# Low-rank decay products ahead of the query and key strips, and identity transposes in three pauses of TensorE

## The chip, the cores and the metric

One NeuronCore of a Trainium2 chip runs the kernel, in one launch. The metric is the device time of that core in microseconds; the median of three runs stands for a kernel. TensorE is called PE below, VectorE DVE, ScalarE ACT, GpSimd POOL, SyncE SP.

## The reference, cut to what matters

A two-layer decoder trunk on 512 tokens of 1024 numbers, all in float32:

```python
for layer in range(2):
    hn = rms_norm(h, ln_mix[layer])
    h = h + (gla_mixer, swa_mixer)[layer](hn, ...)
    h = h + peer_ffn(rms_norm(h, ln_ffn[layer]), ...)
```

The mixer of layer 0 is a gated linear attention. It projects `hn` to queries, keys, values, a gate r and 16 low-rank numbers `lr` per token, and computes the decay as

```python
log_a = log_sigmoid(lr @ w_alpha + b_alpha) / 16
```

Queries and keys are multiplied by exponentials of the running sum of `log_a` before they meet. `peer_ffn` picks 16 of 16,384 experts for each of 8 heads of each token, so 128 per token, weighs each by gelu(u[e] . x) times a softmax gate, and adds up v[e].

## The kernel before, in words

The tokens are four blocks of 128, one token to a partition. Layer by layer and block by block this gives eight **stages**. In stage s the chosen experts of block s are gathered and summed, and beside it the mixer, the projections and the expert choice of the next block are computed: the **preparation** of block s+1. The preparation of the very first block has nothing beside it; it runs alone ahead of stage 0 and is called the **opening** here.

**The gathers.** A stage has 128 picks. For pick n, POOL issues one indirect DMA (L666) that fetches 128 rows of 8 KB, u and v of one expert for each token, 1 MB in all, into slot n mod 9 of `ring` (nine slots). DVE forms the dot product (L1093), ACT the gelu (L1358) and the coefficient (L1361), and then one of two engines adds v: for some picks DVE does it (L1084, into `side`), for the others ACT writes a diagonal matrix (L1369, four buffers) and PE multiplies (L1716, into `acc`). The table `VECTOR` says which: in stage 0, of picks 40 to 47 DVE has 40, 42, 44, 46 and PE 41, 43, 45, 47; of picks 48 to 55 PE has 48, 50, 52, 54. Whoever adds v raises the semaphore `used[slot]`, and POOL waits for `used` of pick n-9 before it issues gather n, in order of n. ACT waits, before it writes the diagonal of a PE pick, for the PE pick four turns earlier.

**The beats.** How a preparation is laid among the picks is written out by hand in the table `AT`: for each engine and piece the beat, which is the number of picks served on that engine before the piece is issued (`beside`, L457). Every engine's queue is in order, so a piece that waits holds up the picks behind it. For the second block, prepared in stage 0, the table is `AT["first"]`: on PE `"q0": 37, "q1": 39, "k0": 43, "k1": 46, "v0": 54`, on ACT `"lr": 49`, on DVE `"absx": 54, "qd": 63`. For the third and fourth block it is `AT["gla"]`: on PE `"q0": 12, "q1": 24, "k0": 29, "k1": 38`, on ACT `"lr": 28`, on DVE `"absx": 43, "qd": 53`. In the opening the pieces follow one another with no picks between them. The third kind of preparation, of layer 1, has no decay.

**The pieces of the attention layer on PE** (`gla`, L1524): eight transposes of the normed input (L1426); two strips of query weights (`left`, L1457, 32 instructions each); the low-rank product `lr` (L1531); two strips of key weights (L1457); the second decay product, called alpha (L1540), which waits for ACT's copy of `lr` to SBUF (L1199); four value strips (L1511); scores (L1550), transposes (L1554), four gate strips (L1511), the state products (L1560, L1581, L1586); the transposes of the output, eight again (L1426); four output strips (L1511, called y); the spread of a gain vector (L1658); eight transposes (L1426); and then the query strips of the expert choice (L1478) and the scores over keys (L1494, L1695). A float32 matmul shows as two instructions in the trace, a transpose as one.

**On the other engines.** DVE in the opening first computes rotary angles (L1103 to L1125), for which it waits on the DMA of the positions, and only then adds the bias to alpha (L720) and takes the chain of the decay through ACT's exponentials to `qd` (L739, L740). After the state products it writes the new state (L780), which PE awaits before y (L1668). SP loads nine strips into `resident`, nine more into the ring's slots in the opening, and streams the rest.

**Progress counters.** `said_by(engine, who, prep, event)` makes an engine wait for an event of another; the value comes from the event's place in the list `EVENTS`, so that list must follow the order in which the events are said.

Of the kernel before, what the change touches and what calls it, by code (L numbers as in the profile page):

```python
# [15 lines left out]
P = 128  # L16
# [131 lines left out]
def opening(engine):  # L148
# [22 lines left out]
}  # L171
EVENTS = {
    "gla": {
        "pe": ["hT_a", "hT", "q", "lr", "k", "alpha", "v", "attn", "kfT", "upd", "r", "o", "upd1", "oT_a", "oT", "y"]
              + SELECT["pe"],
        "act": ["sq", "sqrt", "hT_a", "hT", "lr", "exp", "ln", "decay", "v", "kf", "silu", "osq", "osqrt", "oT_a", "oT"]
               + SELECT["act"],
# [70 lines left out]
def build(nc, x, positions, gain_mix, gain_ffn, strips0, strips1, w_lr, w_alpha, b_alpha, gla_gain,  # L248
# [5 lines left out]
    with ExitStack() as ctx:  # L254
# [152 lines left out]
        def said_by(eng, who, prep, event):  # L407
            eng.wait_ge((chosen if event in CHOSEN[who] else said)[who], prep.value(who, event))
# [269 lines left out]
        def _(dve):  # L678
# [34 lines left out]
            def gla(prep, at):  # L713
                step.restart()
                yield from normed(prep, at)
                yield at["absx"]

                said_by(dve, "pe", prep, "alpha")
                for h in range(HEADS_A):
                    step.mark(dve.tensor_scalar(g_b[:, h], ps[:, 5, h * P:(h + 1) * P], balpha[:, h:h + 1], None,  # L720
                                                ALU.add))
                step.settle()
                say(prep, "absx", dve.scalar_tensor_tensor(g_t, g_b, -1.0, g_b, ALU.mult, ALU.max))
                yield at["b"]
                said_by(dve, "act", prep, "ln")
                step(dve.scalar_tensor_tensor(g_b, g_b, 0.0, g_t, ALU.min, ALU.subtract))
                for h in range(HEADS_A):
                    step.mark(dve.tensor_tensor_scan(g_t[:, h], scan_keep[:], g_b[:, h], 0.0, ALU.mult, ALU.add))
                step.settle()
                chunks = g_t.rearrange("p h (c t) -> p (h c) t", c=P // CHUNK)  # L730
                say(prep, "bdiff", dve.tensor_tensor(
                    g_b.rearrange("p h (c t) -> p (h c) t", c=P // CHUNK),
                    chunks[:, :, CHUNK - 1:CHUNK].to_broadcast([P, HEADS_A * P // CHUNK, CHUNK]), chunks,
                    ALU.subtract))
                yield at["qd"]
                said_by(dve, "act", prep, "decay")
                q, k = ps[:, 2, :].rearrange("p (h t) -> p h t", h=HEADS_A), \
                    ps[:, 3, :].rearrange("p (h t) -> p h t", h=HEADS_A)
                step.mark(dve.scalar_tensor_tensor(g_qd, q, DK ** -0.5, g_eb, ALU.mult, ALU.mult))  # L739
                say(prep, "qd", dve.tensor_tensor(g_kinv, k, g_enb, ALU.mult))  # L740
                said_by(dve, "dve", prep, "qd")
                step.settle()
                say(prep, "kf", dve.tensor_tensor(g_kf, k, g_ef, ALU.mult))
                step(dve.memset(attnT, 0.0))
                yield at["mask"]
                said_by(dve, "pe", prep, "attn")
                alone(dve, passed["dve"])
                say(prep, "attn", dve.copy_predicated(
                    attnT, causal[:].bitcast(U32).rearrange("p (o t) -> p o t", o=1).to_broadcast([P, HEADS_A, P]),
                    ps[:, 4, :].rearrange("p (h t) -> p h t", h=HEADS_A)))  # L750
                yield at["state0"]

                said_by(dve, "pe", prep, "upd")
                last = g_eb.rearrange("p h (c t) -> p h c t", c=2)
                for h in range(HEADS_A):
                    i = dve.scalar_tensor_tensor(state1[:, h], state0[:, h], last[:, h, 0, CHUNK - 1:CHUNK],
                                                 two_banks(0, 1)[:, h * DV:(h + 1) * DV], ALU.mult, ALU.add)
                    if h < HEADS_A - 1:
                        step.mark(i)
                say(prep, "state0", i)  # L760
                said_by(dve, "dve", prep, "state0")
                step.settle()
                yield at["state1"]
                said_by(dve, "act", prep, "osq")
                v = variance(prep, HEADS_A, 1.0 / DV, "ovar")
                yield at["o"]
                r = root(prep, HEADS_A, v, "osqrt")
                for h in range(HEADS_A):
                    i = dve.scalar_tensor_tensor(g_o[:, h], two_banks(0, 1)[:, h * DV:(h + 1) * DV], r[:, h:h + 1],
                                                 g_r[:, h], ALU.mult, ALU.mult)  # L770
                    if h % 2 == 0:
                        step.mark(i)
                    else:
                        step.settle()
                        say(prep, ("o_a", "o")[h // 2], i)
                said_by(dve, "dve", prep, "o")

                said_by(dve, "pe", prep, "upd1")
                for h in range(HEADS_A):
                    i = dve.scalar_tensor_tensor(state0[:, h], state1[:, h], last[:, h, 1, CHUNK - 1:CHUNK],  # L780
                                                 two_banks(4, 5)[:, h * DV:(h + 1) * DV], ALU.mult, ALU.add)
                    if h < HEADS_A - 1:
                        step.mark(i)
                say(prep, "state1", i)
                said_by(dve, "dve", prep, "state1")
                step.settle()
                yield from select(prep, at)
# [626 lines left out]
        def _(pe):  # L1414
            def say(ins):
                ins.then_inc(said["pe"], 1)
# [4 lines left out]
            def turn(src, bank=0, ready=None):  # L1421

                for k in range(KT):
                    if ready and k % CUT == 0:
                        said_by(pe, "dve", ready[0], ready[1] + ("_a", "")[k // CUT])
                    i = pe.transpose(ps[:, bank + k // 4, (k % 4) * P:(k % 4 + 1) * P], src[:, k, :], ident[:])  # L1426
                    if ready and k % CUT == CUT - 1:
                        say(i)
                if not ready:
                    say(i)  # L1430

            def strip(prep, n):

                if n < RESIDENT and prep.first:
                    pe.wait_ge(res_loaded[n], 16 * (prep.layer + 1))
                return weight(prep, n)
# [13 lines left out]
            def left(prep, n, bank, side):  # L1450

                w = strip(prep, n)
                for c in range(2):
                    for k in range(KT):
                        if n == 0 and c == 0 and k % CUT == 0:
                            said_by(pe, "act", prep, ("hT_a", "hT")[k // CUT])
                        i = pe.matmul(ps[:, bank, (2 * side + c) * P:(2 * side + c + 1) * P],  # L1457
                                      w[:, k, c * P:(c + 1) * P], actT[:, k, :], start=(k == 0),
                                      stop=(k == KT - 1))
                return i  # L1460
# [63 lines left out]
            def gla(prep, at):  # L1524
                yield from normed(prep, at)
                yield at["q0"]
                left(prep, 0, 2, 0)
                yield at["q1"]
                say(left(prep, 1, 2, 1))
                for k in range(KT):  # L1530
                    i = pe.matmul(ps[0:RANK, 4, 0:P], wlr[:, k, :], actT[:, k, :], start=(k == 0), stop=(k == KT - 1))  # L1531
                say(i)
                yield at["k0"]
                left(prep, 2, 3, 0)
                yield at["k1"]
                say(left(prep, 3, 3, 1))
                said_by(pe, "act", prep, "lr")
                pe.wait_ge(small_loaded, (prep.p + prep.layer * BLOCKS) * 16 + 16)
                for h in range(HEADS_A):
                    i = pe.matmul(ps[:, 5, h * P:(h + 1) * P], walpha[:, h * DK:(h + 1) * DK], lrT[:], start=True,  # L1540
                                  stop=True)
                say(i)
                for n in range(4):
                    yield at[f"v{n}"]
                    i = right(prep, 4 + n, two_banks(0, 1)[:, n * STRIP:(n + 1) * STRIP])
# [42 lines left out]
                say(i)  # L1588
                update(1)
                yield at["oT"]  # L1590
                turn(g_o.rearrange("p h (a t) -> p (h a) t", t=P), 2, (prep, "o"))
                yield from select(prep, at)

# [68 lines left out]
            def select(prep, at):  # L1662
# [12 lines left out]
                say(i)  # L1675
                spread_gain(prep)
                yield at["h2T"]
                turn(h_next.rearrange("p (k t) -> p k t", k=KT), 0, (prep, "h2"))
                for j in range(PARTS):
                    yield at[f"pq{j}"]  # L1680
# [50 lines left out]
            def stage(s, layer, pieces):  # L1731

                pe.wait_ge(acc_taken, s * 2 + 1)
                beside(serve(s, layer), pieces)

            pe.wait_ge(consts_made, N_CONST_MADE)
            pe.wait_ge(consts_loaded, 16 * N_CONST_LOADS)
            rest = gla(Prep("gla", 0), opening("pe"))
# [59 lines left out]
```

## Time and profile before

| | |
|---|---|
| median of 3 runs | 2906.79 us (2900.58 to 2907.41) |
| the profiled execution, its own time | 2907.78 us |
| its span, first to last instruction | 2906.0 us |
| mean granted TensorE clock | 0.921 |
| PE, DVE, POOL, ACT busy | 78%, 75%, 43%, 41% of the span |
| DMA | 1170.26 MB, mean 403 GB/s |

The span is 1.8 us shorter than the profiled execution's own time, which lies 1.0 us above the median. Times in the rows are counted from the start of the span. In a timeline row the first number is the start, the second the length of the merged group, and in brackets stands how long the engine had been idle before it and who ended that. The granted clock is in parts of 2.4 GHz: 1.00 is 2.4 GHz, 0.50 is 1.2 GHz.

### The profile page before, as it was taken

What the parts mean: (1) busy time and instruction counts of PE and PEld (TensorE: products, weight loads), DVE (VectorE), ACT (ScalarE), POOL (GpSimd) and SP (SyncE); (2) the same over time, 40 slices, a digit from 0 to 9 for tenths busy, and PEclk for the clock granted to TensorE, in tenths of its full rate; (3) what the DMA queues carried; (4) which work ended last, traced back from release to release, by engine and by line L of the source; (5) the groups of instructions that cost most, each with busy time, mean ns of one, the idle gap of its engine ahead of it and who ended that gap; (6) DMA issues with size and microseconds to landing.
All of it is one profiled execution on the core that took longest, in us unless ns stands there. A gap on an engine that the chain in (4) does not pass through costs nothing.

```text
span 2906.0 us, 27009 instructions
## 1 busy us (share of the span) xinstructions
PE 2257.9 (78%) x7300; PEld 1200.6 (41%) x7300; DVE 2185.6 (75%) x5166; ACT 1183.3 (41%) x3457; POOL 1263.8 (43%) x1049
## 2 busy tenths in 40 slices
PE   8678777687877877787787878878778777876667
PEld 6535443354423544243343434433444434432222
DVE  2687768875878757796688876988679876887664
ACT  2144324343443433344444463445534453433333
POOL 0155335443454433444434543354434454345555
PEclk9799899999998998899898998999899998998989
DMA  6499999999999999999999999999999999999998
GB/s 270 174 410 421 413 359 420 421 420 413 404 420 422 420 389 415 421 422 421 421 391 416 422 421 421 388 413 421 421 418 398 420 421 420 404 420 422 421 422 351
DMA packets 170816, 1170.26 MB, mean 403 GB/s; under 512 B 19668, under 2 KB 19928, under 8 KB 36136
## 3 DMA queue, kind: packets, MB, share of 16 engines
q0 software_dynamic: 147456, 1073.81, 89.4%
q1 hardware_dynamic: 23208, 94.74, 8.3%
q8 instruction: 57, 0.93, 0.1%
q14 instruction: 95, 0.78, 0.1%
HBM read 1164.28 MB, written 4.19 MB: 402 GB/s over the span
## 4 chain that ended last, share of the span: by engine, by line
DMA 29%; DVE 14%; PE 10%; issue 6%; POOL 3%; ACT 3%; POOLq 0%; DVEq 0%; ACTq 0%
DMA ring<-in_uv,pick 27%; PE acc L1716 5%; DVE ring L1093 5%; POOL ring L666 3%; PE ps L1511 3%; DVE side L1084 1%; DMA xc<-h 1%; DMA stream<-in_strips 1%; ACT diag L1369 1%; DVE arena L968 1%; DVE arena L949 1%; DVE arena L950 1%; ACT coef L1361 1%; DVE arena L1039 1%; DVE arena L1043 1%
## 5 line engine op out<-in xcount | busy, mean ns | idle before, releaser
L666 POOL DMA_INDIRECT ring<-in_uv,pick x1024 | 1259.3, 1230 | 1616.5 <-PE acc L1716 1084.1
L1716 PE MATMUL acc<-ring,diag 128*128 128x512 f32 x2988 | 1523.6, 652 | 474.6 <-ACT diag L1369 474.1
L1093 DVE CUSTOM_DVE_ANT_0 ring<-ring,h_now 128x1024 f32<-128x1024 f32 x1024 | 1236.0, 1223 | 494.5 <-DMA ring<-in_uv,pick 483.2
L1716 PEld LDWEIGHTS acc<-ring,diag 128*128 128x128 f32 x2988 | 576.0, 204 | 1286.0 <-ACT diag L1369 719.4
L1358 ACT ACTIVATE gelu<-dots 128x1 f32<-128x1 f32 x1024 | 206.1, 201 | 1263.2 <-DVE dots L1093 1261.8
L1084 DVE SCALAR_TENSOR_TENSOR side<-ring,coef,side 128x1024 f32<-128x1024 f32 x270 | 346.1, 1282 | 18.9 <-ACT coef L1361 18.9
L1361 ACT ACTIVATE coef<-gate,gelu 128x1 f32<-128x1 f32 x1024 | 301.9, 295 | 33.2
L1369 ACT ACTIVATE diag<-ident,coef 128x128 f32<-128x128 f32 x747 | 300.1, 402 | 28.2 <-PE acc L1716 3.9
L1511 PE MATMUL ps<-resident,actT 128*128 128x256 f32 x896 | 217.5, 399 | 16.5 <-ACT actT L1170 16.5
L1511 PEld LDWEIGHTS ps<-resident,actT 128*128 128x128 f32 x896 | 175.7, 200 | 59.4 <-ACT actT L1170 18.1
L1478 PE MATMUL ps<-actT,stream 128*128 128x128 f32 x960 | 125.6, 292 | 27.4 <-DMA stream<-in_strips 26.6
L1478 PEld LDWEIGHTS ps<-actT,stream 128*128 128x128 f32 x960 | 122.4, 207 | 47.7 <-DMA stream<-in_strips 34.4
L1511 PE MATMUL ps<-stream,actT 128*128 128x256 f32 x336 | 93.9, 433 | 50.6 <-DMA stream<-in_strips 47.8
L1511 PEld LDWEIGHTS ps<-stream,actT 128*128 128x128 f32 x336 | 70.2, 216 | 80.1 <-DMA stream<-in_strips 64.4
L1358 ACT ACT_TABLE_LOAD x77 | 98.8, 1283 | 1.4
L1093 DVE DVE_READ_ACCUMULATOR2_ANT dots<- 128x1 f32 x1024 | 84.3, 82 | 0.0
L1426 PE MATMUL ps<-ident,arena 128*128 128x128 f32 x224 | 41.8, 343 | 41.8 <-DVE arena L711 21.9
L1306 ACT ACTIVATE arena<-ps 128x256 f32<-128x256 f32 x31 | 11.8, 382 | 134.6 <-PE ps L1478 134.6
L1457 PEld LDWEIGHTS ps<-actT,resident 128*128 128x128 f32 x512 | 61.8, 198 | 7.8 <-issue 7.2
L1457 PE MATMUL ps<-actT,resident 128*128 128x128 f32 x512 | 62.0, 282 | 0.5 <-ACT actT L1174 0.5
L1426 PEld LDWEIGHTS ps<-ident,arena 128*128 128x128 f32 x224 | 33.3, 177 | 64.8 <-issue 32.3
L687 DVE TENSOR_SCALAR stat<-stat 128x1 f32<-128x1 f32 (+2 forms) x24 | 3.8, 160 | 55.2 <-ACT actT L1187 27.3
(196 smaller groups left out, 1439.2 us busy)
## 6 DMA issues: line engine op xcount, KB each, us to landing
stream<-in_strips SPq DMA_DIRECT2D x102, 512.0 KB, 9.3
resident<-in_strips SPq DMA_DIRECT2D x18, 1024.0 KB, 12.3
ring<-in_uv,pick POOLq DMA_INDIRECT x1024, 14.9
ring<-in_strips SPq DMA_DIRECT2D x9, 1024.0 KB, 19.7
arena<-in_keys SPq DMA_DIRECT2D x8, 512.0 KB, 7.8
xc<-in_x SPq DMA_DIRECT2D x4, 512.0 KB, 6.2
h<-arena SPq DMA_DIRECT2D x4, 512.0 KB, 11.5
xc<-h SPq DMA_DIRECT2D x4, 512.0 KB, 7.8
```

The source lines that it names most:

```text
L666: pool.indirect_dma_start(ring[:, n % SLOTS, :], None, tables[layer], bass.IndirectOffsetOnAxis(ap=pick[:, col:col + 1], axis=0),).then_in ...
L949: step.mark(dve.max_index(topi[:, v, 0:8], top[:, v, 0:8], score(i)))
L1084: dve.scalar_tensor_tensor(side[:], ring[:, slot, D:2 * D], coef[:, slot:slot + 1], (side if began else xc)[:], ALU.mult, ALU.add).then_in ...
L1093: dve.tensor_tensor_reduce(ring[:, slot, 0:D], ring[:, slot, 0:D], h_now[:], 1.0, 0.0, ALU.mult, ALU.add, dots[:, slot:slot + 1]).then_inc ...
L1358: act.activation(gelu[:, slot:slot + 1], dots[:, slot:slot + 1], ACT.Gelu).then_inc(gelued, 1)
L1361: act.activation(coef[:, slot:slot + 1], gate[:, col:col + 1], ACT.Copy, scale=gelu[:, slot:slot + 1]).then_inc(weighed, 1)
L1369: act.activation(diag[:, turn % 4, :], ident[:], ACT.Copy, scale=coef[:, slot:slot + 1]).then_inc(diag_ready, 1)
L1426: i = pe.transpose(ps[:, bank + k // 4, (k % 4) * P:(k % 4 + 1) * P], src[:, k, :], ident[:])
L1457: i = pe.matmul(ps[:, bank, (2 * side + c) * P:(2 * side + c + 1) * P], w[:, k, c * P:(c + 1) * P], actT[:, k, :], start=(k == 0), stop=(k ...
L1478: i = pe.matmul(ps[:, 2 + c, (j % 2) * P:(j % 2 + 1) * P], w[:, k, c * P:(c + 1) * P], actT[:, k, :], start=(k == 0), stop=(k == KT - 1))
L1511: i = pe.matmul(dst, actT[:, k, :], w[:, k, :], start=(k == 0 and bias is None), stop=(k == KT - 1))
L1716: m = pe.matmul(acc[:, b * 512:(b + 1) * 512], diag[:, turn % 4, :], ring[:, slot, D + b * 512:D + (b + 1) * 512], start=(r == 0 and i == ...
```

## The change

The low-rank product moves ahead of the two query strips, and takes over their wait for the transposed input. The second product, alpha, moves ahead of the two key strips, and with it its wait for ACT's copy. The list of events follows. DVE gets a wait for the key strips before it reads them, which alpha's event had implied before. The table of beats `AT` stays as it is. For the first block alone, PE transposes the identity into a part of `acc` that nothing reads: 46 times at the start, as soon as POOL has made the identity, and ahead of its waits for the other constants; 24 times ahead of the transposes of the attention's output; and 24 times ahead of the transposes of the second normed input.

```diff
L1426 PE MATMUL ps<-ident,arena x8: 272/272/332, 1747.0 to 1748.2; 128*128 128x128 f32 x8
```

## Rows read from the trace of the kernel before

**Rows 1.** The page, parts 2 and 3: DMA share in tenths; queues.

```profile
DMA  6499999999999999999999999999999999999998
...
q0 software_dynamic: 147456, 1073.81, 89.4%
```

**Rows 2.** Timeline of PE, the opening.

```profile
28.55 1.15 PE L1540 MATMUL ps<-lrT,arena 16*128 16x128 f32 x8
...
45.97 1.29 PE L1550 MATMUL ps<-arena 128*128 128x128 f32 x8 [2.26 <-DVE arena L740]
...
74.48 1.97 PE L1426 MATMUL ps<-ident,arena 128*128 128x128 f32 x8 [2.76 <-DVE arena L769]
77.01 16.03 PE L1511 MATMUL ps<-ring,actT 128*128 128x256 f32 x64 [0.56 <-DVE past L780]
...
98.10 1.97 PE L1426 MATMUL ps<-ident,arena 128*128 128x128 f32 x8 [3.15 <-DVE arena L898]
100.00 2.73 PE L1478 MATMUL ps<-actT,ring 128*128 128x128 f32 x16
...
103.61 2.05 PE L1478 MATMUL ps<-actT,ring 128*128 128x128 f32 x16
```

**Rows 3.** Timelines of POOL and DVE, the opening.

```profile
1.25 0.29 POOL L614 TENSOR_SCALAR_AFFINE_SELECT ident<-ident 128x128 f32<-128x128 f32 x1 [0.24 <-POOL ident L613]
...
30.98 0.17 DVE L1104 CAST arena<-arena 128x4 f32<-128x4 int32 x1 [21.71 <-DMA arena<-in_positions]
...
75.30 1.66 DVE L780 SCALAR_TENSOR_TENSOR past<-arena,ps 128x256 f32<-128x256 f32 x4
```

**Rows 4.** Windows: length, PE (x), PEld, DVE, ACT, POOL, clock, DMA share, GB/s.

```profile
77.00:81.00 4.00, 3.99 (x9) 3.20 (x10) 0.00 (x0) 0.81 (x4) 0.00 (x0) 0.50 0.02 5
81.00:93.00 12.00, 12.00 (x57) 10.29 (x55) 0.00 (x0) 0.00 (x0) 0.00 (x0) 1.00 0.00 0
...
98.00:101.50 3.50, 3.40 (x15) 3.11 (x16) 0.70 (x2) 1.20 (x2) 0.00 (x0) 0.51 0.33 136
```

**Rows 5.** Line 1426 from 0 to 100 us: ns min/median/max, first and last.

```profile
L1426 PE MATMUL ps<-ident,arena x24: 421/421/477, 9.0 to 99.6; 128*128 128x128 f32 x24
```

**Rows 6.** Line 1426 from 1700 to 1760 us, same columns.

```profile
L1426 PE MATMUL ps<-ident,arena x8: 272/272/332, 1747.0 to 1748.2; 128*128 128x128 f32 x8
```

**Rows 7.** Timeline of stage 0, picks 41 to 53, all engines.

```profile
240.29 3.73 PE L1457 MATMUL ps<-actT,resident 128*128 128x128 f32 x32
...
243.87 1.88 PE L1716 MATMUL acc<-ring,diag 128*128 128x512 f32 x4
...
246.56 1.57 POOL L666 DMA_INDIRECT ring<-in_uv,pick  x1 [2.12 <-PE acc L1716]
...
254.49 0.25 ACT L1199 ACTIVATE lrT<-ps 16x128 f32<-16x128 f32 x1
...
254.79 1.84 PE L1540 MATMUL ps<-lrT,arena 16*128 16x128 f32 x8 [2.06 <-ACT lrT L1199]
...
264.77 1.22 DVE L1093 CUSTOM_DVE_ANT_0 ring<-ring,h_now 128x1024 f32<-128x1024 f32 x1
```

**Rows 8.** Timeline of stage 1, third block.

```profile
566.74 0.25 ACT L1199 ACTIVATE lrT<-ps 16x128 f32<-16x128 f32 x1
...
569.79 3.73 PE L1457 MATMUL ps<-actT,resident 128*128 128x128 f32 x32
```

**Rows 9.** Timeline of POOL, late in stage 0.

```profile
367.47 0.94 POOL L666 DMA_INDIRECT ring<-in_uv,pick  x1 [9.90 <-PE acc L1716]
```

**Rows 10.** A window around rows 9, columns as in rows 4.

```profile
364.00:368.40 4.40, 4.38 (x16) 2.69 (x14) 1.42 (x4) 0.90 (x3) 0.93 (x1) 0.97 0.63 211
```

**Rows 11.** DMA issues at 246.5, 145 to 147 and 405.9 to 407: us to landing.

```profile
ring<-in_uv,pick POOLq DMA_INDIRECT x1, 15.7
...
ring<-in_uv,pick POOLq DMA_INDIRECT x1, 8.1
...
ring<-in_uv,pick POOLq DMA_INDIRECT x1, 9.6
```

More of the change, by code:

```diff
@@ L173 @@
     "gla": {
-        "pe": ["hT_a", "hT", "q", "lr", "k", "alpha", "v", "attn", "kfT", "upd", "r", "o", "upd1", "oT_a", "oT", "y"]
+        "pe": ["hT_a", "hT", "lr", "q", "alpha", "k", "v", "attn", "kfT", "upd", "r", "o", "upd1", "oT_a", "oT", "y"]
               + SELECT["pe"],
@@ L736, in gla @@
                 said_by(dve, "act", prep, "decay")
+                said_by(dve, "pe", prep, "k")
                 q, k = ps[:, 2, :].rearrange("p (h t) -> p h t", h=HEADS_A), \
@@ L1430, in turn, with stay_awake @@
                     say(i)
+            def stay_awake(prep, count):
+                if prep.first and prep.layer == 0:
+                    for _ in range(count):
+                        pe.transpose(acc[:, 0:P], ident[:], ident[:])
             def strip(prep, n):
@@ L1454, in left @@
                     for k in range(KT):
-                        if n == 0 and c == 0 and k % CUT == 0:
-                            said_by(pe, "act", prep, ("hT_a", "hT")[k // CUT])
                         i = pe.matmul(ps[:, bank, (2 * side + c) * P:(2 * side + c + 1) * P],
@@ L1526, in gla @@
                 yield at["q0"]
+                for k in range(KT):
+                    if k % CUT == 0:
+                        said_by(pe, "act", prep, ("hT_a", "hT")[k // CUT])
+                    i = pe.matmul(ps[0:RANK, 4, 0:P], wlr[:, k, :], actT[:, k, :], start=(k == 0), stop=(k == KT - 1))
+                say(i)
                 left(prep, 0, 2, 0)
@@ L1529, in gla @@
                 say(left(prep, 1, 2, 1))
-                for k in range(KT):
-                    i = pe.matmul(ps[0:RANK, 4, 0:P], wlr[:, k, :], actT[:, k, :], start=(k == 0), stop=(k == KT - 1))
-                say(i)
                 yield at["k0"]
-                left(prep, 2, 3, 0)
-                yield at["k1"]
-                say(left(prep, 3, 3, 1))
                 said_by(pe, "act", prep, "lr")
@@ L1542, in gla @@
                 say(i)
+                left(prep, 2, 3, 0)
+                yield at["k1"]
+                say(left(prep, 3, 3, 1))
                 for n in range(4):
@@ L1590, in gla @@
                 yield at["oT"]
+                stay_awake(prep, 24)
                 turn(g_o.rearrange("p h (a t) -> p (h a) t", t=P), 2, (prep, "o"))
@@ L1677, in select @@
                 yield at["h2T"]
+                stay_awake(prep, 24)
                 turn(h_next.rearrange("p (k t) -> p k t", k=KT), 0, (prep, "h2"))
@@ L1734, in stage @@
                 beside(serve(s, layer), pieces)
+            pe.wait_ge(consts_made, 2)
+            stay_awake(Prep("gla", 0), 46)
             pe.wait_ge(consts_made, N_CONST_MADE)
```

## The prediction

> **What bounds the kernel now.** The page comes first. The DMA row is at nine tenths or more in every slice but the first, and the gathers' queue takes 89.4% of 16 engines' span [rows 1]. From stage 0 on the kernel is one long line of 1 MB gathers, and a change to PE or ACT counts in two cases only: if it moves the first gather, or if it makes the line run dry. So I read the timeline of each engine in the opening, where no gather runs yet, and then stage 0, where the order of pieces on PE changes beside the picks.
>
> In the opening PE works nearly without a break and has three pauses behind its start: 2.26 us ahead of 45.97, where it waits for DVE's decay, 2.76 us ahead of 74.48 and 3.15 us ahead of 98.10 [rows 2]. After the second and third the granted clock is at 0.50, the 1.2 GHz level, for some microseconds: 9 matmuls take 3.99 us between 77 and 81, against 57 in 12.00 us right behind at 1.00; 98.0 to 101.5 has 0.51 [rows 4]. All 24 transposes of the opening took 421 ns or more [rows 5], against 272 ns for those of a later stage at full clock [rows 6], so the very first ones, at 9.0 us, ran at half speed too.
>
> **The change, part by part.**
>
> *The first pause of work, at the start.* The 46 transposes can begin when POOL has made the identity, at 1.25 + 0.29 = 1.5 us [rows 3]. With the clock up, the first block's own transposes and first matmuls would come out about 1 us sooner (8 + 16 instructions, some of them at half the pace now); at half speed throughout, 46 at 1.84/8 = 0.23 us [rows 7] take 10.6 us and delay what stood at 9.0 by up to 3. Neither moves much: PE has 2.26 us to spare at 45.97, and what it waits for there comes from DVE, which had waited for the positions' DMA until 30.98 [rows 3] before it touched alpha. Alpha was ready at 29.7 (28.55 + 1.15, [rows 2]) and will be ready sooner by the time of two key strips, some 7 us, to no use, as DVE's angles come ahead of it. So the new order is worth 0 in the opening, and the start 0; bounds 1 us of loss (late by 3 less 2.26) and no gain. The longer pause at 45.97 can shift the half-speed stretch behind it by at most one such stretch, about 1.7 us either way.
>
> *The output's transposes.* The 24 take 24 x 2.05/16 = 3.1 us at the pace of a full-clock group of 128 columns [rows 2], about the pause of 2.76, so delay is 0 to 0.3 us. The gain of faster transposes does not count, for y starts at 77.01 when DVE has finished the state (75.30 + 1.66 = 76.96, [rows 3]). What counts is the clock: 9 matmuls at 12.00/57 = 0.21 us take 1.9 us where they took 3.99 [rows 4]. Gain 2.0 us.
>
> *The second norm's transposes.* Filling 3.15 us with 3.1 us of work keeps 2.4 GHz. The first group of four comes out sooner by three spacings of 0.1 and 0.15 of its own length (421 less 272 ns [rows 5, 6]), 0.5 us, and the first 16 instructions of the query take 2.05 instead of 2.73 us [rows 2]: 0.7. Gain 1.2 us, and the chain to the first gather follows it. The opening together: 2.0 + 1.2 = 3.2 us sooner; bounds 0 (clock not held) and 4.9 (with the 1.7 above).
>
> *Alpha in stage 0.* The beats are not moved. PE now reaches alpha at beat 43 (k0), but ACT copies `lr` at its own beat 49, behind picks 43 to 48. Already before, with alpha behind k1 at beat 46, PE stood there for 2.06 us and got the copy at 254.49 + 0.25 [rows 7]. ACT's time does not change, as its diagonals for 43, 45, 47 and 48 need only the four buffers freed up to pick 41. So PE stands from about 240.3 to 254.8, 14.5 us instead of 2.06. Queued behind that wait are picks 43 and 45 and both key strips. And POOL's gather 52 waits for pick 43, with 53 and all others behind it in order.
>
> Count from 254.79: alpha takes 1.84 us (half clock) and ends at 256.6. The 32 instructions of k0 take 3.73 us at full clock [rows 7] and twice that at half; with the clock back some 3.4 us after work begins, as between 98.1 and 101.5 [rows 4], 1.6 us at half do the work of 0.8, and k0 ends at 256.6 + 1.6 + 2.9 = 261.1 (bounds 260.3 all full, 264.1 all half). Pick 43 takes 1.88, to 263.0, and POOL issues gather 52 about 0.8 us later (246.56 against 243.87 + 1.88 [rows 7]), at 263.8 instead of 246.56. That is 17 us late, and the ring's reserve is what stands between issue and landing: 15.7 us now, 8.1 and 9.6 us for gathers issued to a dry queue [rows 11]. Gather 53 follows at 263.8 + 1.8 = 265.6, lands at 273.7 to 275.2, and its dot product, at 264.77 before [rows 7], comes then: 8.9 to 10.4 us late. I take 9.7, the middle; with the bounds of k0 it is 8.1 to 13.4. The kernel shows such an event already: POOL waited 9.90 us for a PE pick ahead of 367.47, and in the window around it the DMA share is 0.63, where it is otherwise full [rows 9, 10]. There the lost time was 1.6 us; here the hold is longer. Nothing gives it back, since the line of gathers is full behind it. Picks 45 and 47 are released at 265 and 271 and slots 54 and 56 are not needed before that at 2.6 us a gather (1.05 MB at the page's mean of 403 GB/s), so the line runs dry once.
>
> *The rest, at nothing.* In stages 1 and 2 ACT copies `lr` at beat 28 and alpha stands at 29: the copy at 566.74 comes before PE's k0 at 569.79 [rows 8], and alpha's 1.15 us [rows 2] only change places with the key strips. The low-rank product moves ahead of the query strips, 1.9 us more at one beat and less at another; gathers are issued 15.7 us ahead of landing [rows 11], which covers it, and if it did not each would cost 1.9 us. DVE's new wait for `k` comes at beat 53 or 63 against 38 or 46 on PE, long fulfilled; `absx` on DVE still follows alpha. SP, and POOL otherwise, are passed by nothing.
>
> The sum: -3.2 + 9.7 = +6.5 us. Against the profiled execution (span 2906.0, own time 2907.78) that gives 2914.3; the median of the runs shown lies 1.0 lower, so I say **2913.3 us**, 0.22% slower. About 0.3% (8.7 us) is what a measurement of this kernel can tell from no change.
>
> **The rivals.**
>
> *The clock is not held.* Row first: at 98.10 PE began eight transposes, at 100.00 other matmuls, and the clock rose by 101.5 [rows 2, 4]; against that, after 77.01, with other matmuls only, it rose by 81. So transposes seem to count as work, and the identity's should. The Trainium skill, "TensorE: Matmul & The Clock Gate", Part 4 (PE-mode transpose), says the contrary: the full clock does not engage for transposes, which do not count as busy time in the same way. By that the opening gains nothing, and this rests on one row against it. Then -0 + 9.7, and 0.5 us for transposes that overrun the pauses: +10.2, **2917.0 us**, slower by 0.35%. It decides from the point where the opening's gain is under 1 us. A clock that falls in one pause in spite of the filling gives nearly the same. 0.22.
>
> *A second dry spell.* PE's backlog (k1, 47, 48, 50, 52, then v0 and v1, 7 us) makes POOL wait again before pick 54; price like rows 9 and 10, or up to 4 us: +10, 2917. Against it: by the count above POOL is ahead by several us. 0.08.
>
> *The ring covers the wait.* If the stall of PE were hidden, only the opening would be left: -3.2, **2903.6 us**. It needs PE to release pick 43 before about 254; ACT's copy at 254.49 [rows 7] speaks against it, unless ACT runs ahead in a way that the trace does not show. 0.08.
>
> *Decay sooner in the opening.* If the positions' DMA landed sooner for any reason, the wait of 2.26 us at 45.97 would go as well: +4.2, 2911. 0.04.
>
> **How the numbers follow.** The forecast has 0.58, with a range of its own from 2909 to 2917. The range for 8 in 10 is 2903.5 to 2919: it takes in the rival that hides the wait, the one without a clock, and most of the 13.4 of an all-half-clock k0. Slower by over 0.3%: 0.2 of the forecast's own chance (0.12), most of the first rival (0.17) and of the second (0.06), together 0.35. Faster by over 0.3%: needs more than the opening can give; 0.03. Within: 0.62.
>
> **What would show it.** Right: clock 1.00 from 74 to 81 and 98 to 101; the first gather issued at about 113.4 instead of 116.6; in stage 0 PE idle some 14 us ahead of alpha with ACT's copy as releaser, a POOL wait of over 10 us ahead of the gather behind pick 43, and a DMA share well under 1 in a stretch of some 9 us around 260. Stages 1 and 2 without a wait at alpha. Wrong: a DMA share of 1 through that stretch, or a first gather at 116 still; or a loss in a stage that I costed at nothing.

## The result, and the profile after

The changed kernel takes 2916.27 us in the median of nine runs, the kernel before 2906.79 in the median of nine. The ratio is 1.0032, with a 95% interval of 1.002 to 1.0043, so it is slower by 9.5 us by the medians and by 5.8 to 12.5 us by the interval. The forecast was 2913.3 us, 6.5 us slower. One of the nine runs of each kernel was far slower than its others (10080.12 and 2988.51 us), and the ratio leaves these two out.

The fence under "The change" holds a row of the trace. In code the new order reads, cut to what bears on stage 0:

```diff
                 yield at["k0"]
-                left(prep, 2, 3, 0)
-                yield at["k1"]
-                say(left(prep, 3, 3, 1))
                 said_by(pe, "act", prep, "lr")
...
+                left(prep, 2, 3, 0)
+                yield at["k1"]
+                say(left(prep, 3, 3, 1))
```

First the opening, on PE's timeline after. The columns are as in [rows 2]; line numbers are those of the changed kernel, where the identity transposes are L1437, the other transposes L1427, the two decay products L1535 and L1544, the strips of the output L1516.

```profile
1.60 6.70 PE L1437 MATMUL acc<-ident 128*128 128x128 f32 x46 [1.60 <-POOL ident L614]
9.02 1.06 PE L1427 MATMUL ps<-ident,arena 128*128 128x128 f32 x8 [0.73 <-DVE arena L711]
...
20.23 1.15 PE L1544 MATMUL ps<-lrT,arena 16*128 16x128 f32 x8
...
45.64 2.07 PE L1557 MATMUL ps<-arena 128*128 128x128 f32 x8 [3.09 <-DVE arena L741]
...
71.25 2.84 PE L1437 MATMUL acc<-ident 128*128 128x128 f32 x24
74.08 1.44 PE L1427 MATMUL ps<-ident,arena 128*128 128x128 f32 x8
76.61 14.08 PE L1516 MATMUL ps<-ring,actT 128*128 128x256 f32 x64 [1.09 <-DVE past L781]
...
92.53 2.84 PE L1437 MATMUL acc<-ident 128*128 128x128 f32 x24
95.75 1.31 PE L1427 MATMUL ps<-ident,arena 128*128 128x128 f32 x8 [0.38 <-DVE arena L899]
97.18 2.02 PE L1483 MATMUL ps<-actT,ring 128*128 128x128 f32 x16
```

The output strips take 14.08 us where they took 16.03 [rows 2], and the first query strip's 16 instructions 2.02 instead of 2.73. Alpha comes at 20.23 instead of 28.55, and the pause ahead of the scores has not shrunk for it but grown, from 2.26 to 3.09 us. The windows of the same kernel show the clock (columns as in [rows 4]): at 1.00 behind both filled pauses, and at 0.50 still behind the one ahead of the scores.

```profile
45.60:49.00 3.40, 3.36 (x14) 3.27 (x15) 1.91 (x3) 0.40 (x1) 0.00 (x0) 0.50 1.01 422
...
76.60:81.00 4.40, 4.39 (x20) 3.91 (x21) 0.00 (x0) 0.35 (x2) 0.00 (x0) 1.00 0.00 1
...
95.70:99.00 3.30, 3.13 (x24) 2.69 (x24) 0.65 (x1) 1.20 (x2) 0.00 (x0) 1.00 0.33 133
```

The first gather, from POOL's timeline of the same kernel, is issued at 113.09 us; in the kernel before it was at 116.61.

```profile
113.09 1.34 POOL L666 DMA_INDIRECT ring<-in_uv,pick  x1 [106.59 <-DVE pick L1047]
```

Then stage 0, from the timelines of PE, POOL, ACT and DVE after, to be held against [rows 7]:

```profile
234.55 1.88 PE L1725 MATMUL acc<-ring,diag 128*128 128x512 f32 x4
...
250.55 0.25 ACT L1200 ACTIVATE lrT<-ps 16x128 f32<-16x128 f32 x1
...
250.85 2.07 PE L1544 MATMUL ps<-lrT,arena 16*128 16x128 f32 x8 [14.42 <-ACT lrT L1200]
252.85 5.90 PE L1462 MATMUL ps<-actT,resident 128*128 128x128 f32 x32
258.59 3.60 PE L1725 MATMUL acc<-ring,diag 128*128 128x512 f32 x8
...
261.28 0.94 POOL L666 DMA_INDIRECT ring<-in_uv,pick  x1 [20.77 <-PE acc L1725]
...
266.82 1.23 DVE L1094 CUSTOM_DVE_ANT_0 ring<-ring,h_now 128x1024 f32<-128x1024 f32 x1 [9.74 <-DMA ring<-in_uv,pick]
...
270.56 1.23 DVE L1094 CUSTOM_DVE_ANT_0 ring<-ring,h_now 128x1024 f32<-128x1024 f32 x1 [1.31 <-DMA ring<-in_uv,pick]
```

Read it from the top. PE has done pick 41 at 236.4 and stands 14.42 us until ACT's copy, which has its place behind pick 48 on ACT. Alpha and the first key strip follow and take 7.9 us, most of it at half clock (0.50 in windows from 250 to 256, 0.70 from 256 to 258), and only then come picks 43 and 45. POOL has waited 20.77 us for that and issues gather 52, whose dot product DVE starts at 266.82 after 9.74 us of waiting for the DMA. Three windows of the same kernel show the hole in the DMA share, the last number but one:

```profile
250.00:254.00 4.00, 3.15 (x13) 2.92 (x14) 1.85 (x3) 1.27 (x5) 0.00 (x0) 0.50 0.93 387
254.00:263.00 9.00, 9.00 (x46) 7.09 (x45) 3.05 (x5) 1.29 (x5) 1.41 (x2) 0.82 0.08 20
263.00:267.00 4.00, 4.00 (x29) 3.28 (x28) 0.18 (x1) 0.00 (x0) 2.34 (x3) 1.00 0.89 336
```

The missing share adds up to 9.0 us (0.07 x 4 + 0.92 x 9 + 0.11 x 4). The dot product of gather 53 comes at 270.56, 5.8 us later than in [rows 7]: 9.3 us of loss less the 3.5 that the opening gave. In the third block's preparation, in stage 1, there is no wait at alpha (from the timeline after, to [rows 8]), and none in stage 2, where alpha follows a pick without a pause at 928.16:

```profile
569.90 0.25 ACT L1200 ACTIVATE lrT<-ps 16x128 f32<-16x128 f32 x1
...
572.53 1.15 PE L1544 MATMUL ps<-lrT,arena 16*128 16x128 f32 x8
573.61 3.84 PE L1462 MATMUL ps<-actT,resident 128*128 128x128 f32 x32
```

### The profile page after: what moved, and what is told of

It reads as the page before. It is cut to its first block, busy times and chain, and to the rows that moved or that the text cites. A ratio compares the mean times of both kernels' runs of the same rounds, so it can differ in the third digit from the quotient of the medians.

```text
span 2914.3 us, 27199 instructions
## 1 busy us (share of the span) xinstructions
PE 2271.6 (78%) x7394; PEld 1209.2 (41%) x7394; DVE 2185.0 (75%) x5166; ACT 1183.4 (41%) x3457; POOL 1248.4 (43%) x1049
## 4 chain that ended last, share of the span: by engine, by line
DMA 28%; DVE 14%; PE 11%; issue 6%; POOL 3%; ACT 2%; POOLq 0%; DVEq 0%; ACTq 0%
DMA ring<-in_uv,pick 26%; PE acc L1725 6%; DVE ring L1094 5%; POOL ring L666 3%; PE ps L1516 3%; DVE side L1085 1%; DMA xc<-h 1%; DMA stream<-in_strips 1%; ACT diag L1370 1%; DVE arena L1040 1%; DVE arena L969 1%; DVE arena L1044 1%; DVE arena L950 1%; DVE arena L1031 1%; DVE arena L951 1%
## 5 line engine op out<-in xcount | busy, mean ns | idle before, releaser
L666 POOL DMA_INDIRECT ring<-in_uv,pick x1024 | 1244.0, 1215 | 1640.1 <-PE acc L1725 1081.1
L1516 PE MATMUL ps<-resident,actT 128*128 128x256 f32 x896 | 218.2, 400 | 15.5 <-ACT actT L1171 15.5
L1516 PEld LDWEIGHTS ps<-resident,actT 128*128 128x128 f32 x896 | 176.2, 200 | 58.1 <-ACT actT L1171 17.1
L1516 PE MATMUL ps<-stream,actT 128*128 128x256 f32 x336 | 98.9, 450 | 48.0 <-DMA stream<-in_strips 45.2
L1516 PEld LDWEIGHTS ps<-stream,actT 128*128 128x128 f32 x336 | 72.7, 224 | 79.5 <-DMA stream<-in_strips 62.6
L1427 PE MATMUL ps<-ident,arena 128*128 128x128 f32 x224 | 38.4, 319 | 35.2 <-DVE arena L711 16.7
L1307 ACT ACTIVATE arena<-ps 128x256 f32<-128x256 f32 x31 | 11.8, 381 | 128.6 <-PE ps L1483 128.5
L1427 PEld LDWEIGHTS ps<-ident,arena 128*128 128x128 f32 x224 | 30.0, 164 | 58.8 <-issue 27.3
```

The costliest lines, as they stand in the source:

```text
L666: pool.indirect_dma_start(ring[:, n % SLOTS, :], None, tables[layer], bass.IndirectOffsetOnAxis(ap=pick[:, col:col + 1], axis=0),).then_in ...
L1516: i = pe.matmul(dst, actT[:, k, :], w[:, k, :], start=(k == 0 and bias is None), stop=(k == KT - 1))
```

## The experiments

Each kernel was timed in turns with the kernel before: experiments 1 to 4 on one chip, 5 to 8 on a second and 9 to 11 on a third. A median and the ratio to before with its 95% interval stand for each, and between groups the ratios are what to compare. A single profile's own time wanders by more than the opening moves it, so times of events near the edit say more about the mechanism than spans do.

**1. The transposes alone.** The order of products of before, with the three fillings:

```diff
+            pe.wait_ge(consts_made, 2)
+            stay_awake(Prep("gla", 0), 46)
...
+                stay_awake(prep, 24)
```

> The old order of products with the identity transposes alone. My theory (opening 3.5 us sooner, the whole loss from alpha's wait in stage 0): 3.0 to 3.5 us faster than before, first gather at 113.1, PE idle 2 us at alpha in stage 0, no hole in the DMA share around 255. Rival (the gain of the opening is lost again in later stages, or the transposes are worth nothing by themselves): 0, within 1 us of before.

Measured: 2904.13 us, ratio 0.9985 (0.9975 to 0.9994), 4.4 us faster. The first gather is issued at 111.86, 1.2 us sooner than expected, and PE idles 2.1 us at alpha; from 240 to 270 the DMA share is 1.01. The rival falls: the transposes are a gain by themselves. The 1.2 us lie behind the scores' pause. It is 3.24 us long, longer than in the changed kernel, and yet the clock stays at 1.00 behind it (window of 45.6 to 49), where the changed kernel has 0.50:

```profile
46.02 1.16 PE L1556 MATMUL ps<-arena 128*128 128x128 f32 x8 [3.24 <-DVE arena L740]
...
47.45 3.62 PE L1517 MATMUL ps<-resident,actT 128*128 128x256 f32 x16
```

**2. The order alone.** The changed kernel with the filling switched off:

```diff
-                if prep.first and prep.layer == 0:
+                if False:
                     for _ in range(count):
```

> The new order alone, no identity transposes. My theory: first gather at 116.6 as before, hole of some 10 us in the DMA share near 260, 10 us slower than before (ratio 1.0034). Rival (the new order is worth something in the opening, or the transposes carry part of the loss): 6 us slower or less, or a first gather ahead of 116.

Measured: 2919.15 us, ratio 1.0035 (1.0022 to 1.0047), 10.2 us slower by the ratio. The first gather is at 116.62 and PE idles 14.46 us at alpha. Its windows:

```profile
255.00:258.00 3.00, 3.00 (x15) 2.78 (x15) 1.74 (x3) 0.50 (x2) 0.00 (x0) 0.50 0.64 265
258.00:267.00 9.00, 9.00 (x42) 7.09 (x42) 2.55 (x5) 1.28 (x5) 1.23 (x2) 0.77 0.01 5
```

The loss sits in the order, and what the order does to the first gather is nothing (116.62 against 116.61).

**3. One number of the beat table.** ACT's copy for the second block goes ahead of PE's alpha:

```diff
-        "act": {"sq": 27, "var": 34, "hT": 37, "lr": 49, ...
+        "act": {"sq": 27, "var": 34, "hT": 37, "lr": 42, ...
```

> The change with one number of the beat table altered: ACT copies lr at beat 42 instead of 49 in stage 0, ahead of PE's alpha at 43. My theory: PE's idle time at alpha falls from 14.4 us to under 2, the hole in the DMA share goes, and the kernel is 3 to 3.5 us faster than before, so 12 to 13 us faster than the changed kernel. Rival (the new order loses time in other places too, such as stages 1 and 2 or the pieces' new lengths): between 2909 and 2914 us.

Measured: 2904.09 us, ratio 0.9986 (0.9977 to 0.9995). PE's timeline has no wait at alpha, and the window over the place of the hole has a share of 1.01:

```profile
239.25 1.16 PE L1544 MATMUL ps<-lrT,arena 16*128 16x128 f32 x8
240.34 3.84 PE L1462 MATMUL ps<-actT,resident 128*128 128x128 f32 x32
```

```profile
254.00:263.00 9.00, 4.79 (x9) 1.83 (x8) 7.63 (x14) 2.97 (x11) 6.63 (x5) 0.88 1.01 421
```

So it is not the order that costs, but the order with a beat that no longer fits it. The ratio is that of the transposes alone (0.9986 against 0.9985): the new order, mended, shows no gain either.

**4. A shorter wait.** The same number at 46.

> The same number at 46, a shorter wait by three picks. My theory of a reserve in the ring: PE idles about 7 us instead of 14.4 at alpha, gather 52 is issued about 7.5 us sooner and hardly misses its turn, the loss falls from 10 to 1 to 3 us, net -2.5 to 0 against before. Rival (the loss is in proportion to PE's idle time): half of it remains, 5 us, net +1.5 to +2.

Measured: 2907.47 us, ratio 0.9995 (0.9986 to 1.0004). PE idles only 4.58 us, less than I had counted, and yet POOL waits 12.24 us and the DMA share falls to 0.59 and 0.67 in two windows of 4 us, 3.0 us missing. The total (4.1 us faster to 1.2 slower) lies nearer to the reserve's theory than to the rival's, but 3.0 us lost for 4.58 of idling is also in proportion to the 9.0 for 14.42 of the changed kernel. So this run does not show that a wait of this length is hidden. Counted from the first gather, gather 52 goes out 8.0 us later than in experiment 3 (141.63 us for 133.66), and from its issue to its dot product it takes 7.4 us here and 11.8 there: the reserve was 4.4 us, and 3.6 were lost. PE's rows show a part of the delay:

```profile
244.60 2.07 PE L1544 MATMUL ps<-lrT,arena 16*128 16x128 f32 x8 [4.58 <-ACT lrT L1200]
246.60 6.12 PE L1462 MATMUL ps<-actT,resident 128*128 128x128 f32 x32
```

The two groups take 8.1 us, against 4.9 at full clock in experiment 3. PE's idling costs twice: as such, and by the clock behind it.

**5. No transposes at the start.** Experiment 3 less the 46.

> Beat 42 as in the run before, without the 46 transposes at the start; the 24 and 24 stay. My theory (the start is worth nothing because DVE's decay chain hangs on the positions' DMA): the first gather is issued at 113.1 give or take 0.5, the time is that of the run with all three within 1 us. Rival (the start's speed counts): first gather at 114 or later, 1 us slower.

Measured: 2904.68 us, ratio 0.9996 (0.9987 to 1.0004), in its interval not to be told from experiment 3. But the first gather is issued at 111.64, 1.4 us *sooner*, which neither theory had. The pause ahead of the scores is 1.77 us here, not 3.03, and the window of 44 to 50 keeps a clock of 1.00. Both theories spoke of the start, and the 1.4 us lie behind the pause, where the clock fell in experiment 3 (0.53 from 45.6 to 49). But the shorter pause is not shown to be the reason. Experiment 1 kept the clock through 3.24 us, and experiment 9, whose opening has the 46 transposes and the code of the changed kernel, kept it through 2.98 and issued the first gather at 111.56:

```profile
45.72 1.16 PE L1560 MATMUL ps<-arena 128*128 128x128 f32 x8 [2.98 <-DVE arena L741]
```

The five others with that opening (the changed kernel and experiments 3, 4, 8 and 10) lost the clock there and issued it between 113.05 and 113.62. So the same opening comes out in two ways, 1.5 to 2.1 us apart, and this run does not show what the 46 transposes do to the first gather.

**6. The angles out of alpha's way.** Experiment 3, and in the opening DVE's angles go behind the sums of the decay, ACT's sines behind its exponentials:

```diff
             for piece in rest:
-                if piece == "absx":
+                if piece == "qd":
                     angles()
-                if piece == "qd":
 
                     dve.wait_ge(consts_act, 2)
...
-                if piece == "ln":
+                if piece == "v":
                     act.wait_ge(consts_dve, 1)
```

> Beat 42, and DVE's rotary angles, with their wait for the positions' DMA, moved from ahead of alpha's bias to ahead of the step qd in the opening, ACT's sines behind the decay's exponentials. My theory (the angles' wait hides the early alpha): PE's idle 3.1 us at 45.6 goes almost whole, with it the half-clock stretch behind (1.7 us), so the first gather comes 4 to 5 us sooner than 113.1, and the kernel is 8 us faster than before (2899). Rival (something else releases attn at 45.6, or the gate strips' DMA holds PE next): first gather within 1 us of 113.1.

Measured: 2899.70 us, ratio 0.9976 (0.9964 to 0.9987), 7 us faster than before: the lowest median of all, and below both kernels. The first gather is at 108.13, 4.9 us sooner than in experiment 3. PE's timeline has no idle time ahead of the scores, which begin at 42.38 instead of 45.55; the other 1.8 of the 4.9 us are the half-clock stretch that stood behind that pause:

```profile
42.38 1.05 PE L1556 MATMUL ps<-arena 128*128 128x128 f32 x8
```

DVE waits for the positions at 31.41, as before, but now with the decay's sums behind it, and the next step is `qd`:

```profile
28.05 0.69 DVE L731 TENSOR_TENSOR arena<-arena 128x512 f32<-128x512 f32 x1
31.41 0.17 DVE L1105 CAST arena<-arena 128x4 f32<-128x4 int32 x1 [2.67 <-DMA arena<-in_positions]
...
36.30 0.69 DVE L740 SCALAR_TENSOR_TENSOR arena<-ps,arena 128x512 f32<-128x512 f32 x1 [0.41 <-ACT cosb L1399]
```

**7. The same with the old order.** Experiment 1 with the angles moved.

> The same move of the angles and the same transposes with the old order of products, alpha behind the key strips. My theory: alpha comes 8 us later than in the new order, the angles then stand between its chain and qd, and PE idles 1 to 2 us at attn: first gather 1 to 2.5 us later than in the new order with the angles moved. So the new order is worth that much once the angles are out of its way. Rival (the order is worth nothing in the opening at all): same first gather in both, within 0.5 us.

Measured: 2903.35 us, ratio 0.9985 (0.9975 to 0.9995). The first gather is at 108.30, against 108.13, and PE has no pause ahead of the scores, which begin at 42.56:

```profile
27.56 1.15 PE L1545 MATMUL ps<-lrT,arena 16*128 16x128 f32 x8
42.56 1.05 PE L1555 MATMUL ps<-arena 128*128 128x128 f32 x8
```

My theory falls: alpha 7.3 us later still leaves DVE done in time, since the four value strips on PE cover the whole chain. The order of the products moves the first gather by 0.2 us at most, with the angles in the way or without. The intervals of the ratios of 6 and 7 overlap, so their medians' difference is not shown to be real.

**8. Half of the idle time filled.** Experiment 4, with transposes into a free bank ahead of the wait:

```diff
+                if prep.kind == "gla" and not prep.first and isinstance(prep.p, int) and prep.p == 1:
+                    for _ in range(42):
+                        pe.transpose(ps[:, 5, 0:P], ident[:], ident[:])
                 said_by(pe, "act", prep, "lr")
```

> ACT's copy at beat 46, as in the run that kept 4.6 us of PE's idle time at alpha, with 42 identity transposes into a free bank ahead of that wait in stage 0. My theory (half of that run's loss is the clock: after 4.6 us of idling alpha and the first key strip took 8.1 us instead of 5.0): the clock stays at 1.00, POOL's wait ahead of gather 52 falls from 12.2 to about 9 us, the hole in the DMA share near 255 goes, 2 to 3 us faster than that run. Rival (the loss is PE's idle time itself): no difference between the two.

Measured: 2905.82 us, ratio 0.9997 (0.9988 to 1.0006). It doesn't decide: the 42 ended 2.75 us ahead of the copy, the clock fell all the same (0.50 from 244 to 248), and alpha with the strip took 7.8 us.

**9. The wait filled whole.** 68 instead of 42.

> The run with 42 filling transposes left 2.75 us of PE's wait open and the clock fell all the same. Now 68, which at 0.113 us each last the whole wait. My theory (part of the loss is the clock): clock 1.00 through 240 to 256, alpha and the first key strip together take 5.0 us instead of 7.9 to 8.1, POOL's wait ahead of gather 52 falls from 12.2 and 13.2 by about 3 us, hardly a hole in the DMA share near 255; 2 to 3 us faster than the run without filling. Rival (the idle time itself costs): the hole stays.

Measured: 2907.15 us, ratio 0.9999 (0.9990 to 1.0008). PE's rows:

```profile
237.70 7.59 PE L1543 MATMUL ps<-ident 128*128 128x128 f32 x68
245.22 1.15 PE L1547 MATMUL ps<-lrT,arena 16*128 16x128 f32 x8
246.30 3.84 PE L1462 MATMUL ps<-actT,resident 128*128 128x128 f32 x32
```

The clock stayed up and the two groups took 4.9 us. But ACT's copy came at 241.70 here, so the filling overran it by 3.3 us and gave most of this back: POOL's wait is 11.07 us, and the hole 2.1 us (0.48 from 252 to 256) instead of 3.0. By the total no gain is shown for either filling.

**10. The changed kernel with its wait filled.** Copy at 49 as in the change, 126 transposes.

> The changed kernel with its copy at beat 49, and 126 identity transposes into a free bank ahead of alpha's wait in stage 0, the length of the 14.4 us. My theory: the clock's part of the loss is the same 3 us here, so gather 52 is issued at about 258.5 instead of 261.3, POOL waits 18 us instead of 20.8, 2.5 to 3 us faster than the changed kernel; the other 6 to 7 us stay, as ACT's beat sets them. Rival (the DMA's restart sets the loss): no difference.

Measured: 2911.67 us, ratio 1.0020 (1.0010 to 1.0029), against 1.0032 for the changed kernel. PE's rows:

```profile
236.04 13.92 PE L1543 MATMUL ps<-ident 128*128 128x128 f32 x126
251.18 1.15 PE L1547 MATMUL ps<-lrT,arena 16*128 16x128 f32 x8 [1.22 <-ACT lrT L1200]
252.26 3.84 PE L1462 MATMUL ps<-actT,resident 128*128 128x128 f32 x32
```

POOL's wait is 18.35 us instead of 20.77, and the missing share 6.6 us (0.57 x 4 + 4 + 0.08 x 4, from windows of 252 to 264) instead of 9.0. So some 2.4 of the 9.0 us are the clock's, and 6.6 the wait's own. That is one profile of each; in the totals the gain is not shown, as the intervals overlap (1.0010 to 1.0029, and 1.0020 to 1.0043).

**11. The best kernel with a cold start.** Experiment 6 less the 46 transposes.

> Angles moved and beat 42, without the 46 transposes at the start. There PE had no pause left before the output's transposes, so its start should count now. My theory: first gather 1 to 1.5 us later than 108.1, which is not yet to be told in the total time. Rival (the start is worth nothing either way): 108.1 within 0.3.

Measured: 2900.77 us, ratio 0.9977 (0.9967 to 0.9986). The first gather is at 110.39, 2.3 us later than with them, more than either theory had; the totals are alike. The eight transposes took 1.94 us where they take 1.06, the low-rank product 3.60 where it takes 2.08, and both query strips 7.73 for 7.41. With no pause ahead of the scores, the start counts.

## Why the prediction was right, and where it was not

**The gathers as the bound, and stage 0 as the place: right.** The two halves of the change, taken apart, gave -4.4 and +10.2 us by their ratios; forecast were -3.2 and +9.7. The rival in which the ring covers the wait fell with the DMA share of 0.08 from 254 to 263; that of a second dry spell too, for the share is 1.00 or more in windows of 4 us from 267 to 303.

**Alpha's wait: right in kind and place.** Forecast were 14.5 us of idle PE, measured 14.42. Gather 52 was to be issued at 263.8 in the old kernel's time, 260.6 with the opening's gain taken off, and went out at 261.28. The term that was mis-sized lies between: the first key strip was put at 4.5 us, with the clock back 1.6 us into it. But the window of 254 to 256 still has 0.50, and the strip, begun at 252.85, took 5.90. The restart of the queue was put too dear: gather 53 followed 52 by 1.24 us where 1.8 were counted, and had its dot product 8.0 us after its issue where 8.1 to 9.6 were. The two misses made up for each other, which is luck: 9.3 us of loss at gather 53 for 9.7. That a stand of PE empties the ring in this way is shown by experiment 3, where one number of the table removes the stand and the hole, and by 4 and 10, where the hole is smaller with a shorter stand and with the clock kept.

**The opening: right in its terms, with some luck in its sum.** Forecast 3.2, measured 3.5 at the first gather: 1.95 for the output strips (2.0), 0.5 for the transposes behind the second norm (0.5), 0.7 for the query strip (0.7), and 0.4 from ahead of the output strips (0). The luck is in the scores' pause: the clock fell there before and after. Where it stayed up, with the same opening in experiment 9, the gain was 5.1 us. The forecast had allowed for that stretch with 1.7 us either way. The waiting of DVE on the positions as the cover of the early alpha was right as far as it went. Experiment 7 adds that there was a second cover, PE's own value strips, that I had not seen: with the first one gone, alpha's old place still cost nothing.

**The start: put at 0, and neither shown nor refuted.** The 46 transposes made the pause ahead of the scores longer (3.0 to 3.6 us, for 1.77 without them), and the scores began at 45.6 to 46.1 with them and at 45.78 without: what PE gains ahead of a fixed event it waits again. The 1.4 us between experiments 5 and 3 are the clock behind that pause, which fell in some runs of one and the same opening and not in another; what decides it is open. Once the pause was gone, in experiments 6 and 11, the 46 were worth 2.3 us.

**The rival without a clock: false.** It was given 0.22. The trace after decides it, in two windows over the 46 transposes alone (columns: length, PE with its count, PEld, ACT, clock, DMA share, GB/s; the clock column has no record yet that early, so the pace has to be read):

```profile
1.60:4.60 3.00, 3.00 (x14) 3.00 (x15) 0.00 (x0) 1.00 0.84 229
4.60:8.30 3.70, 3.69 (x34) 3.45 (x32) 0.00 (x0) 1.00 0.92 362
```

At first 14 in 3.00 us, 0.21 each, then 34 in 3.69, 0.11 each: the clock rose under transposes and nothing else. The next eight, at 9.02, then took 1.06 us, and without the 46 (experiment 5, and the kernel before) 1.94. And it stays up under them, over 13.8 us in experiment 10 (columns with POOL ahead of the clock):

```profile
236.10:249.90 13.80, 13.80 (x126) 13.62 (x125) 1.21 (x3) 0.00 (x0) 1.00 1.02 422
```

The Trainium skill, "TensorE: Matmul & The Clock Gate", Part 4 (PE-mode transpose), says that transposes do not engage the full clock; here the measurement differs, and decides.

**The end.** The median moved by 9.5 us where 6.5 were forecast. The interval (5.8 to 12.5) holds the forecast. The prediction said that nothing gives the loss back, since the line of gathers is full behind it. That does not hold as it stands: the two profiles are 5.8 us apart at gather 53, 3.0 at the first gather of stage 1 and 8.3 at the end. Nor is a gain carried whole. In experiment 7 the gathers are ahead by 8.3 us at the first, 12.4 at the first of stage 1 and 4.0 at the last, and the ratio gives 4.4 us (1.5 to 7.3); in experiment 5 it is 5.0 us at the first, and the ratio gives 1.2 (from 3.8 faster to 1.2 slower). What sets the rest in the later stages was not tried, and stays open.

## What to carry to other kernels

In an order of pieces written out by hand, a piece that moves on one engine takes its wait with it. Look up, at its new place, the beat of what it waits for on the other engine, and count what is queued behind it: here one number of a table was worth 12 to 13 us (2916.27 against 2904.09; by the ratios 1.0032 against 0.9986), more than the change itself. A ring of buffers hides a stall only up to the time between issue and landing less that of a lone transfer, and then charges the full rest: in the changed kernel 15.7 less 5.5 us were hidden of the 18.2 by which gather 52 was late, and its dot product came 8.1 us late. And before an operand is made ready sooner, move the waits that stand between it and its user, one by one until none is left: two covers lay over alpha. And measure one opening more than once: a single profile's clock moved the first gather by 1.5 us or more here with the same opening.

## What the runs showed of the hardware that I had not expected

Transposes of an identity, 128 by 128 in float32, raise the clock from 1.2 to 2.4 GHz and hold it, as the rows above show, at 0.11 us each.

The length of a pause alone does not tell whether the clock falls behind it. It fell behind pauses of 2.03 us (experiment 2) and 2.26 us (before) ahead of the scores, and of 2.75 us behind 4.75 us of transposes (experiment 8). It stayed behind pauses of 1.77 us (experiment 5), 2.98 us (experiment 9) and 3.24 us (experiment 1) ahead of the same scores. At one and the same pause of 2.06 us ahead of alpha in stage 0, alpha then took 1.84 us in the kernel before and 1.16 in experiment 1.

And a stand of PE has a second price behind it: in the changed kernel 14.42 us of standing cost 9.0 us of DMA, and some 2.4 of these came from the slower work after it (experiment 10).
